# Context keys in three passes over split parts, and three split buffers in the head stage

## The edit

The context tokens are kept as high and low float32r parts, with scale applied but not the shift; two columns are added behind the 256 tokens, the latent and the context shift, also in two parts. Context keys are made in three passes over the split weights, and ScalarE adds the context shift's column when it copies the keys out of PSUM. A key unit's raw buffer is given back after its split. Split buffers are three in the head stage, and four again from the mixing stage on. VectorE's low part of the next key unit goes ahead of the second rotation of a head. Rows of the first modulation are kept in the two distance tables instead of in the context tensor.

```diff
-    RAWS, MORE, HALVES = 3, 2, 4
+    RAWS, MORE, HALVES, MORE_HALVES = 3, 2, 3, 1
...
+        self.part, self.part_former = [], []
+        held = [None] * self.HALVES
+        for n in range(len(plan)):
+            if n == self.index[MIX_ORDER[0]]:
+                held += [None] * self.MORE_HALVES
+            for _ in range(2 if self.is_split(n) else 0):
+                b = min(range(len(held)), key=lambda b: -1 if held[b] is None else held[b])
+                self.part_former.append(held[b])
+                held[b] = len(self.part)
+                self.part.append(b)
...
 def load(self, sp, n):
             if self.is_split(old):
                 self.wait_split(sp, old)
-            if self.kinds[old] not in ("split", "tokens"):
+            if self.kinds[old] not in ("split", "tokens", "both"):
                 self.wait_read(sp, old)
...
 def split_high(self, act, n):
-            m = 2 * self.nth(n) + half
-            if m >= self.HALVES:
-                act.wait_ge(self.used, m - self.HALVES + 1)
+            former = self.part_former[2 * self.nth(n) + half]
+            if former is not None:
+                act.wait_ge(self.used, former + 1)
...
+        def parts_of(g):
+            which, first, m, k = groups[g]
+            if which == 1:
+                return tuple(x[:, k, 0:CTX] for x in h_ctx)
+            return tuple(x[:, k, first * P:(first + m) * P] for x in (h_hi, h_lo))
...
 @block.scalar
-            act.wait_ge(shift_ready, 1)
-            for g in range(KT, 2 * KT, 2):
-                context_value(g)
+            for g in range(KT, 2 * KT):
+                high_part(g)
...
+                pair = k_bank[bank_of(h, "context")]
                 for j in range(2):
-                    pair = k_bank[bank_of(h, "context")][j]
-                    s.activation(keys[:, j, SEQ:], pair[:, 0:CTX], ACT.Copy)
-                    last = s.activation(key_shift[:, j:j + 1], pair[:, CTX:CTX + 1], ACT.Copy)
+                    s.activation(key_shift[:, j, :], pair[j][:, CTX:CTX + 2], ACT.Copy).then_inc(shift_kept, 1)
+                act.wait_ge(shift_kept, 2 * h + 2)
+                for j in range(2):
+                    last = s.activation(keys[:, j, SEQ:], pair[j][:, 0:CTX], ACT.Identity, bias=key_shift[:, j, 1:2])
...
 @block.vector
 def shift_columns():
-                v.tensor_copy(h_ctx[:, :, CTX:CTX + 1], cols[:, 0, 0, :, None]).then_inc(shift_ready, 1)
+                dve.wait_ge(low, KT)
+                shift, hi, lo = (cols[:, :, 0, :].rearrange("p s k -> p k s"), *(x[:, :, CTX:CTX + 2] for x in h_ctx))
+                chain.step(v.tensor_copy(hi, shift))
+                v.tensor_tensor(lo, shift, f32(hi), ALU.subtract).then_inc(shift_ready, 1)
...
-            for g in range(KT + 1, 2 * KT, 2):
-                context_value(g)
+            for g in range(KT, 2 * KT):
+                low_part(g)
...
                     turn_keys(0, 0)
                     rotate_own()
+                    stream.split_low(v, dve, unit["k", 1], 1)
                     turn_keys(0, 1)
-                    stream.split_low(v, dve, unit["k", 1], 1)
...
-                turn_keys(h, 1)
                 if h + 1 < HEADS:
                     stream.split_low(v, dve, unit["k", h + 1], 1)
+                turn_keys(h, 1)
...
 @block.tensor
 def context_keys(h):
-                stream.wait_loaded(pe, unit["k", h])
-                w = stream.whole(unit["k", h], KT)
+                for half in range(2):
+                    stream.wait_parts(pe, unit["k", h], half)
+                w = [stream.parts(unit["k", h], half, KT // 2) for half in range(2)]
...
                 for j in range(2):
+                    out = slice(j * P, (j + 1) * P)
                     for k in range(KT):
-                        mm = nc.tensor.matmul(pair[j][:, 0:CTX + 1], w[:, k, j * P:(j + 1) * P], h_ctx[:, k, :],
-                                              start=(k == 0), stop=(k == KT - 1))
+                        mm = three(nc, pair[j][:, 0:CTX + 2], tuple(x[:, k % 4, out] for x in w[k // 4]), tuple(x[:, k, :] for x in h_ctx),
+                                   k == 0, k == KT - 1)
...
-            h_ctx = t.sb("h_ctx", [P, KT, CTX + 1])
+            h_ctx = tuple(t.sb("h_ctx_" + x, [P, KT, CTX + 2], F32R) for x in ("hi", "lo"))
```

More of the change, by code:

```diff
@@ L129, in __init__, with extend @@
         self.pe_read, self.dve_read = p.sem("st_pe_read"), p.sem("st_dve_read")
-    def extend(self, p, weights):
+    def extend(self, p, weights, parts):
         self.raw += [p.sb(f"st_raw{self.RAWS + b}", [P, UNIT]) for b in range(self.MORE)]
         self.raw += [weights[:, b * UNIT:(b + 1) * UNIT] for b in range(self.MORE)]
+        for x, kept in (("hi", self.hi), ("lo", self.lo)):
+            kept += [parts.sb(f"st_{x}{self.HALVES + b}", [P, UNIT // 2], F32R) for b in range(self.MORE_HALVES)]
     def is_split(self, n):
@@ L186, in places @@
         at = slice(half * UNIT // 2, (half + 1) * UNIT // 2)
-        m = (2 * self.nth(n) + half) % self.HALVES
+        m = self.part[2 * self.nth(n) + half]
         return self.raw[self.slot[n]][:, at], self.hi[m][:], self.lo[m][:]
@@ L389, in attend @@
         mod_bias, gain = p.sb("at_mod_bias", [P, 2, KT]), p.sb("at_gain", [P, KT])
-        key_shift = p.sb("at_key_shift", [P, 2])
+        key_shift = p.sb("at_key_shift", [P, 2, 2])
         sums = p.sb("at_sums", [P, TILES])
@@ L412, in attend @@
         summed, scaled, turned, high, low = (p.sem("at_" + s) for s in ("summed", "scaled", "turned", "high", "low"))
-        ctx_valued = [p.sem("at_ctx_valued_act"), p.sem("at_ctx_valued_dve")]
+        shift_kept = p.sem("at_shift_kept")
         q_copied = p.sem("at_q_copied")
@@ L431, in mod_unit @@
             return mod_space[place % 2][:, pair:pair + 2, :].rearrange("p k n -> p (k n)")
-        row = h_ctx[:].rearrange("p k n -> p (k n)")[0:2, 0:2 * D]
+        rows = [t[0:2, 0:D] for t in (decay, back)]
         row_bank = [k_bank[block // 2][block % 2] for block in range(4)]
@@ L447, in t_bank, with side_of @@
             return s_bank[g % S_BANKS][:, 0:m * P]
[L449 to L454, removed]
+        def parts_of(g):
[3 more added lines that the diff above has]
+            return tuple(x[:, k, first * P:(first + m) * P] for x in (h_hi, h_lo))
+        def side_of(g):
+            return int(groups[g][0] == 1)
         block = ctx.enter_context(nc.Block())
@@ L500, in load_distances @@
                     act.wait_ge(s_read, 3 * h)
+                else:
+                    act.wait_ge(cols_done, 2)
                 act.dma_start(decay[:], a["ahead"]).then_inc(dist_loaded, 16)
@@ L529, in high_part @@
                 act.wait_ge(turned, g + 1)
[L530 to L535, removed]
+                s.activation(parts_of(g)[0], t_bank(g, m), ACT.Identity, scale=scale_col(side_of(g), k)).then_inc(high, 1)
             def copy_q(b):
@@ L670, in turn_keys @@
                     dve.wait_ge(k_rotated, n)
-                c1, c2 = (key_shift[:, j:j + 1] for j in range(2))
+                c1, c2 = (key_shift[:, j, 0:1] for j in range(2))
                 v.scalar_tensor_tensor(out=keys[:, 0, cols], in0=k1, scalar=c1, in1=turn[:, 0, cols], op0=ALU.add, op1=ALU.mult)
@@ L706, in copy_rows @@
                 dve.wait_ge(mod_done, {2: 2, 3: 4, 0: 6, 1: 8}[block])
-                v.tensor_copy(row[:, block * HALF:(block + 1) * HALF], row_bank[block][0:2, :]).then_inc(rows_copied, 1)
+                v.tensor_copy(rows[block // 2][:, block % 2 * HALF:(block % 2 + 1) * HALF], row_bank[block][0:2, :]).then_inc(rows_copied, 1)
             def both(c):
@@ L734, in low_part @@
                 _, first, m, k = groups[g]
-                dve.wait_ge(high, latent_group(g) + 1)
-                v.scalar_tensor_tensor(out=part(h_lo, first, m, k), in0=t_bank(g, m), scalar=scale_col(0, k), in1=f32(part(h_hi, first, m, k)),
-                                       op0=ALU.mult, op1=ALU.subtract).then_inc(low, 1)
+                dve.wait_ge(high, g + 1)
+                hi, lo = parts_of(g)
+                v.scalar_tensor_tensor(out=lo, in0=t_bank(g, m), scalar=scale_col(side_of(g), k), in1=f32(hi), op0=ALU.mult, op1=ALU.subtract).then_inc(low, 1)
             def make_own():
@@ L744, in make_own @@
                 last.then_inc(own_ready, 1)
[L746 to L749, removed]
             dve.wait_ge(decay_loaded, 16)
@@ L829, in turn_rows @@
                 for k in range(KT):
-                    at = slice(kind * D + k * P, kind * D + (k + 1) * P)
-                    tr = nc.tensor.transpose(turned_cols[:, :, kind, k], row[:, at], ident[0:2, 0:2])
+                    at = slice(k * P, (k + 1) * P)
+                    tr = nc.tensor.transpose(turned_cols[:, :, kind, k], rows[kind][:, at], ident[0:2, 0:2])
                 tr.then_inc(cols_done, 1)
@@ L839, in turn_group @@
                     old = g - S_BANKS
[L840 to L843, removed]
```

(18 more changed lines are left out.)

## The computation

```python
hc = _modulate(_rms_norm(cx, gain[0]), csh1, csc1)      # context: 256 tokens, shift and scale of its own
h = _modulate(_rms_norm(lat, gain[0]), sh1, sc1)        # latent: 1024 tokens
kv = hc @ w_in[:, IN_SPLITS[0]:IN_SPLITS[2]]            # context keys and values
k, v = jnp.split(kv, [RET_QK_W], axis=-1)
k = (_heads(k, RET_HEADS, RET_DK) * RET_DK ** -0.5)     # 4 heads of 256
...
q, k, v, g_ret, glu_a, glu_b, gate_a, gate_b = jnp.split(h @ w_in, IN_SPLITS, axis=-1)
q = _rotary(_heads(q), *rope)                           # latent keys and queries are rotated
k = _rotary(_heads(k), *rope)
```

## Baseline

| | |
|---|---|
| time, median of 3 runs | 862.22 us (860.94 to 862.53) |
| the profiled execution: time; span of the slowest core | 860.27 us; 858.5 us |
| PE busy | 682.7 us, 80% |
| VectorE (DVE) busy | 573.8 us, 67% |
| ScalarE (ACT), GpSimd (POOL) busy | 213.9 us, 214.3 us |
| context keys, line 873: 128 records | 28.8 us |
| latent keys, lines 276 to 278: 128 records each | 53.4, 51.5, 51.5 us |
| low parts of weights on VectorE, line 216: 34 | 41.4 us |
| sums of the late modulation, line 696: idle before them | 9.7 us, for their loads |

### Profiler output for the unedited kernel

One profiled execution on the slowest core, in us unless ns is written; L12 is line 12 of the kernel. 1 busy time (PEld: TensorE's weight loads), 2 busy tenths in 40 slices (PEclk: granted clock), 3 DMA queues, 4 the chain that ended last, 5 costly groups with the idle time before them and its releaser, 6 DMA issues. The chain is left out here.

```text
span 858.5 us, 7927 instructions; the slowest of 8 cores (848.4 to 858.5 us)
## 1 busy us (share of the span) xinstructions
PE 682.7 (80%) x2656; PEld 424.9 (49%) x2656; DVE 573.8 (67%) x1400; ACT 213.9 (25%) x411; POOL 214.3 (25%) x187
## 2 busy tenths in 40 slices
PE   5999995899999999999875777768676766766664
PEld 1268895788885787877562423223232422222221
DVE  1265259989895858789659575766666676655553
ACT  2365301202124521597411111102020201000001
POOL 0010320626251000000016342423343343333410
PEclk9999998899999999999986999999999999999998
DMA  8993647546466941799949999999999999999992
GB/s 258 346 311 119 196 152 240 208 174 231 159 246 182 337 194 50 231 318 345 353 174 301 344 344 343 328 335 349 343 333 335 342 348 329 339 342 345 333 342 116
DMA packets 37497, 236.36 MB, mean 275 GB/s; under 512 B 6224, under 2 KB 6608, under 8 KB 10960
## 3 DMA queue, kind: packets, MB, share of 16 engines
q0 software_dynamic: 19008, 134.23, 45.6%
q1 hardware_dynamic: 17296, 96.38, 33.0%
q10 hardware_dynamic: 1152, 5.24, 1.8%
HBM read 235.29 MB, written 0.54 MB: 275 GB/s over the span
## 5 line engine op out<-in xcount | busy, mean ns | idle before, releaser
L1819 PE MATMUL pr_acc<-pr_row,pr_diagonal 128*128 128x512 f32 x512 | 255.1, 627 | 125.2 <-DVE pr_diagonal L1756 121.1
L1605 POOL DMA_INDIRECT pr_row<-in_experts,pr_expert x124 | 135.1, 1089 | 403.6 <-PE pr_acc L1819 210.1
L1819 PEld LDWEIGHTS pr_acc<-pr_row,pr_diagonal 128*128 128x128 f32 x512 | 89.3, 192 | 287.2 <-DVE pr_diagonal L1756 214.7
L1746 DVE SCALAR_TENSOR_TENSOR pr_row<-pr_row,h 128x1024 f32<-128x1024 f32 x128 | 156.7, 1224 | 99.4 <-DMA pr_row<-in_experts,pr_expert 99.1
L1589 ACT ACTIVATE pr_acts<-pr_dots 128x1 f32<-128x1 f32 x128 | 25.9, 202 | 305.6 <-DVE pr_row L1746 305.5
L1756 DVE TENSOR_SCALAR pr_diagonal<-ident,pr_acts,pr_gates 128x128 f32<-128x128 f32 x128 | 50.0, 390 | 35.7 <-ACT pr_acts L1589 35.5
L356 DVE SCALAR_TENSOR_TENSOR conv<-padded,taps,conv 128x128 f32<-128x128 f32 x240 | 69.9, 367 | 0.0
L276 PE MATMUL at_k_bank<-h_hi,st_hi 128*128 128x512 f32 x128 | 53.4, 417 | 6.9 <-DVE at_tmp L675 5.8
L696 DVE SCALAR_TENSOR_TENSOR st_raw<-st_raw,c_row 128x1024 f32<-128x1024 f32 x32 | 51.2, 1648 | 9.7 <-DMA st_raw<-in_w_mod_late 9.7
L277 PE MATMUL at_k_bank<-h_lo,st_hi 128*128 128x512 f32 x128 | 51.5, 403 | 0.0
L278 PE MATMUL at_k_bank<-h_hi,st_lo 128*128 128x512 f32 x128 | 51.5, 402 | 0.0
(11 more groups left out here) (296 smaller groups left out, 986.6 us busy)
## 6 DMA issues: line engine op xcount, KB each, us to landing
st_raw<-in_w_mod_late SPq DMA_DIRECT2D x16, 1024.0 KB, 6.9
mod_space<-in_w_mod SPq DMA_DIRECT2D x8, 1024.0 KB, 16.5
st_raw<-in_w_glu SPq DMA_DIRECT2D x8, 1024.0 KB, 6.8
st_raw<-in_w_query SPq DMA_DIRECT2D x5, 1024.0 KB, 15.6
st_raw<-in_w_k SPq DMA_DIRECT2D x4, 1024.0 KB, 6.0
st_raw<-in_w_q SPq DMA_DIRECT2D x4, 1024.0 KB, 6.1
st_raw<-in_w_g SPq DMA_DIRECT2D x4, 1024.0 KB, 6.3
st_raw<-in_w_gate_b SPq DMA_DIRECT2D x4, 1024.0 KB, 16.6
```

The lines of the kernel that those rows point to most:

```text
L1605: nc.gpsimd.indirect_dma_start(rows[at % RING], None, a["experts"], bass.IndirectOffsetOnAxis(ap=expert[:, ORDER[at]:ORDER[at] + 1], axis= ...
L1746: v.scalar_tensor_tensor(out=u, in0=u, scalar=1.0, in1=h2[:], op0=ALU.mult, op1=ALU.mult, accum_out=dots[:, slot:slot + 1]).then_inc(dotte ...
L1819: nc.tensor.matmul(acc[half][:], diagonal[at % DIAGONALS][:], rows[at % RING][:, D + half * HALF:D + (half + 1) * HALF], start=(at == 0), ...
```

## Timing with the edit

New time over old: 0.9961, so close to no change.

| | before | after |
|---|---|---|
| time, median of 18 runs each | 861.87 us | 857.90 us |
| ratio, 95% interval | | 0.9961 (0.9948 to 0.9974) |
| profiled execution, time | 860.27 us | 860.84 us |
| span of the core shown | 858.5 us (core 2) | 859.1 us (core 6) |

The change makes the kernel 0.4% faster. The two profiled executions do not show it in their totals: one execution scatters by over 1 us, and its slowest core by more.

The account below looks back on a forecast made before the run. In the head stage TensorE and VectorE wait on each other, in head 1 both on loads. Head 0 saves about 1 us, head 1 about 5, the rest about 0.5: 862.2 becomes 855.9 us, range 851.5 to 861.5.

Parts of the forecast that it names:

- the spacing of the passes: Context product: 258-column passes start about 0.12 us apart, 48 take about 5.8 us, saving 1.3 us in each of four heads.
- the way behind the head stage: Mixing stage: it follows the heads' end, so the gain of the heads carries through to 855.9 us.
- The feared case: Context product: 258-column passes cost nearly 0.23 us, 4 us more per head, eating the load gain; 868 us; slower 0.09.
- Most of the 5.63 us wait for a load goes; say 5: Head 1: buffer freed by about 107 us, late-modulation load goes at 111.7 us, VectorE's wait shrinks by about 5 us.
- VectorE is then busy without a gap, so the gain passes through: Head 1: after the load wait VectorE has no gap up to the next rotation of keys, so about 5 us is kept.
- this cost: Every head but the last: next split's low part, 1.21 us, moves ahead of the rotation, on the path in heads 1 and 2.
- Head 0 saves about 1 us: Head 0: context product saves 1.3 us, extra low parts give back about 0.5 us; about 1 us saved in the sum.
- the extra low parts: Head 0: the extra low parts give back about 0.5 us of the product's saving.
- I count heads 2 and 3 as even: Heads 2 and 3: no net gain or loss, with GpSimd's rotation and the shorter product set against the moved low part.
- three split buffers in place of four cost nothing: Head stage: a split's second half waits until the former head's last product is nearly done, leaving about 3 us before VectorE's need.

## Review

### Why the forecast held in direction and range, and where its terms missed

The forecast was 855.9 us (851.5 to 861.5), a gain of 6.3 us; measured were 857.90 us and a ratio of 0.9961, a gain of 3.4 us by the ratio, little more than half. Below, the mean core is the mean span of the cores at a granted clock of 0.955 and above; on it the change saves 4.5 ± 0.3 us. Main cause: a key unit's raw buffer comes free after its split and not after the context product, so the load of late modulation that takes this buffer in head 1 goes when the product starts and not when it has ended (at 114.3 us for 118.9 us on the slowest cores). With the late return put back alone, 3.3 ± 0.6 us of the 4.5 us are gone. That mechanism was forecast; the spacing of the passes and the way behind the head stage came as forecast, the other terms missed. Single times are those of the slowest core of each trace, core 2 before and core 6 after:

- Passes of 258 columns start 0.12 us apart, forecast from the 0.116 us of 128-column fp32 records: right. The product takes 6.0 us for 7.2 in head 0 and 6.05 us for 7.12 in the others. The feared case, a spacing near the 0.23 us of 512-column passes, did not come. (Its price of 868 us does not follow from 4 us in each of four heads, which would be 16 us.)
- "Most of the 5.63 us wait for a load goes; say 5": mis-sized. The wait itself fell to 1.04 us, but the wait ahead of it grew from 2.34 to 5.86 us, which the forecast had taken as fixed. Of these 3.5 us, 2.0 us are the later issue: the load was to go at 111.7 us and went at 113.9 us, as it still goes only when the product of head 1 starts, and the kernel is later by then. Another 1.3 us are the transfer: three units of 1 MB leave together instead of one and share 276 to 297 GB/s, 3.5 to 3.8 us a unit, and the first of them lands after 7.1 us for 5.8. On all cores the stretch from the product's start to the end of the sums fell from 18.8 to 15.8 us: 3 us, not 5. The Trainium skill, DMA: Bandwidth & Descriptors, Specifications, gives about 358 GB/s as a core's share of HBM when both cores of a stack stream. The trace after agrees on the whole, 287 to 335 GB/s a core from 116 to 128 us, but not for each 4 us: from 116 to 120 us four cores moved 385 to 414 GB/s and the other four 256 to 299.
- "VectorE is then busy without a gap, so the gain passes through": half right. From the sums' end to the second rotation of head 1 it takes 1.6 us longer than before (37.6 for 36.0 us). No wait grew there; work did. 1.1 us of it is the low part of the next key unit, which now stands ahead of that rotation (the first fence is before, the second after). The forecast had named this cost and counted it even with what it gives back. By itself the move is even: with the low part put back behind the rotation the kernel takes 850.5 ± 0.5 us on the mean core against 850.7.

```profile
169.58 0.74 DVE L672 SCALAR_TENSOR_TENSOR at_keys<-at_k_bank,at_key_shift,at_turn 128x512 f32<-128x512 f32 x1
...
172.22 1.21 DVE L216 TENSOR_TENSOR st_lo<-st_raw,st_hi 128x1024 fp32r<-128x1024 f32 x1
```

```profile
169.90 1.21 DVE L230 TENSOR_TENSOR st_lo<-st_raw,st_hi 128x1024 fp32r<-128x1024 f32 x1
171.03 0.73 DVE L687 SCALAR_TENSOR_TENSOR at_keys<-at_k_bank,at_key_shift,at_turn 128x512 f32<-128x512 f32 x1
```

  The rest is convolution, 0.6 us more on the mean of the cores (18.9 for 18.3 us). It scatters from 16.6 to 20.9 us between cores in both kernels, with what GpSimd does beside it, so that the change causes these 0.6 us is not shown. The same 20 steps, before and after, and GpSimd's operations beside the second:

```profile
161.59 8.07 DVE L356 SCALAR_TENSOR_TENSOR conv<-padded,taps,conv 128x128 f32<-128x128 f32 x20
```

```profile
159.80 10.17 DVE L370 SCALAR_TENSOR_TENSOR conv<-padded,taps,conv 128x128 f32<-128x128 f32 x20
```

```profile
160.98 1.34 POOL L634 TENSOR_TENSOR at_keys<-at_keys,at_tmp 128x512 f32<-128x512 f32 x1
162.28 0.58 POOL L627 TENSOR_TENSOR at_glu_b<-at_glu_b,at_edge 128x160 f32<-128x160 f32 x1
162.94 0.53 POOL L628 TENSOR_TENSOR padded<-at_glu_a,at_glu_b 128x160 f32<-128x160 f32 x1
163.43 2.45 POOL L230 TENSOR_TENSOR st_lo<-st_raw,st_hi 128x1024 fp32r<-128x1024 f32 x1
```

  The Trainium skill, SBUF — State Buffer, SBUF: two separate sides, says that VectorE's operations with two SBUF inputs and GpSimd's that read SBUF take one pair of ports in turn, each for a whole instruction. The traces agree: with GpSimd idle 16 such steps took 4.27 us, which makes some 5.3 us for 20 (an estimate), and the 10.17 us are 4.8 us more, about what GpSimd's four operations take (4.9 us).
- "Head 0 saves about 1 us": wrong. The product saves 1.2 us there, but it starts 1.4 us later after the split (22.5 for 21.2 us). Every group of context tokens now passes ScalarE and VectorE one after the other: VectorE starts on them 0.7 us later after the split, and from there to the product it takes 0.7 us more (read from the timelines, not tested). The forecast had 0.5 us for the extra low parts. The rotation behind it comes 0.3 us later too, and the start of the kernel is 0.4 to 1.1 us later, for a cause that stays open.
- "I count heads 2 and 3 as even": too low, they save 2 us (83.7 for 85.8). That is about what their two products are shorter by, 1.07 us each (some 0.4 us may be the low part that left this stretch: with it put back they take 84.1 us), and such a length reaches the end there: with a fourth pass (low part by low part), 1.9 us more in each product, these two heads take 3.9 us more and head 0 takes 1.9 us more, while head 1 takes none; the whole kernel takes 6.9 ± 0.3 us more. In head 1 the loads end the stretch, and the shorter product gains nothing.
- The mixing stage and all behind it carry the gain through: 590.9 us from its start for 590.5.

The total came near by luck, as terms erred in opposite directions. The forecast's terms add up to 6.5 us (it wrote 6.3). In the traces head 0 gives 1.5 us less than that, the later start 0.7, the loads 2 and the rest of head 1 1.6, and heads 2 and 3 give 1.5 us more. That leaves some 2.2 us, and the traces show 2.3 us at the mixing stage's start, while the timed executions show 4.5 us on the mean core; the rest is within the scatter of two traces on either side. That three split buffers in place of four cost nothing was forecast and not tested alone.

### What to carry to other kernels

When a buffer is freed earlier, look at what its load then shares the transfer rate with: the wait that ends sooner can move into the one ahead of it. Price a new preparation step (here splitting the context tokens) on the path of the first use, not by its engine's total. Where two engines wait on each other in turn, a small wait (some 0.9 us ahead of the first rotations of heads 2 and 3, where the fourth pass came through in full) can already say that the other engine's work is on the path. When two stages are compared, look at what moved across the mark between them.

### What the runs showed of the hardware

Which of VectorE and GpSimd is held up changes with small shifts in time. In head 1 of the changed kernel GpSimd's low part of 1024 columns took 2.45 us beside convolution steps, and the 20 steps took 10.17 us. In head 2 it was the other way round: the low part took 5.88 us, and the 20 steps beside it 5.95 us (8.06 us before):

```profile
145.15 4.27 DVE L370 SCALAR_TENSOR_TENSOR conv<-padded,taps,conv 128x128 f32<-128x128 f32 x16
...
206.97 5.95 DVE L370 SCALAR_TENSOR_TENSOR conv<-padded,taps,conv 128x128 f32<-128x128 f32 x20
```

```profile
210.40 5.88 POOL L230 TENSOR_TENSOR st_lo<-st_raw,st_hi 128x1024 fp32r<-128x1024 f32 x1 [2.36 <-ACT st_hi L217]
```

The first row, 16 steps, is one with GpSimd idle.

TensorE's clock fell where it had to wait. Ahead of the context product of head 2 it waits for the second rotation of head 1. On core 5 of the changed kernel it stood still for 3.73 us, and the granted clock was 0.50, the lower of its levels (1.2 GHz), from 172 to 178 us; passes of 258 columns started 0.215 us apart, and the product took 8.6 us for 6.05:

```profile
173.04 0.58 PE L290 MATMUL at_k_bank<-h_ctx_hi,st_hi 128*128 128x258 f32 x1 [3.73 <-DVE at_tmp L690]
```

```profile
174.00:178.00 4.00, 4.00 (x21) 4.00 (x20) 1.30 (x5) 0.00 (x0) 2.59 (x4) 0.50 0.65 272
```

In that trace four of the eight cores waited 2.27 to 3.73 us there, and the product took 7.5 to 8.6 us at a granted clock of 0.66 to 0.77; the other four waited at most 1.46 us and took 6.05 us at 1.00. Before, it was two cores, with waits of 1.92 and 1.97 us and 8.9 us for 7.12. With the low part put back behind the rotation, three of six cores still show it.
